# The out-projection moved into the sparse-attention block, and three of the eight final stores issued by ScalarE

**Trace summary.** The page is one execution under the profiler, slowest core; times in us unless marked ns, Lnnn a source line. Parts: engine busy times, 40 slices in busy tenths (PEclk is TensorE's granted clock), DMA queues, the critical chain, the costliest instruction groups (busy, mean ns, idle before and its releaser), DMA issues. The chain is left out here.

```text
span 1985.8 us, 27212 instructions
## 1 busy us (share of the span) xinstructions
PE 1920.5 (97%) x10461; PEld 1574.5 (79%) x10461; DVE 1125.8 (57%) x1633; ACT 731.7 (37%) x1152; POOL 181.7 (9%) x179
## 2 busy tenths in 40 slices
PE   8999999999999998999999999999988999999998
PEld 7788788888788876668888878888777788888786
DVE  6435565566435547735665553558655567777533
ACT  7442542222324436624222232424643442222322
POOL 2201020000002004401000000200141020000001
PEclk9999999999999999999999999999999999999999
DMA  7311223332323520023323322242010223322331
GB/s 240 126 45 44 75 85 100 102 95 85 106 96 82 142 80 1 1 85 106 96 85 106 98 93 95 65 117 85 11 44 2 83 77 102 110 85 85 106 96 43
DMA packets 138567, 167.73 MB, mean 84 GB/s; under 512 B 28354, under 2 KB 106727, under 8 KB 138471
## 3 DMA queue, kind: packets, MB, share of 16 engines
q1 hardware_dynamic: 138291, 166.37, 27.3%
q10 hardware_dynamic: 180, 0.05, 0.0%
HBM read 164.29 MB, written 2.10 MB: 84 GB/s over the span
## 5 line engine op out<-in xcount | busy, mean ns | idle before, releaser
L195 PE MATMUL bank<-h_hi,w_hi 128*128 128x512 f32 x2192 | 860.1, 392 | 15.1 <-DVE h_lo L1666 6.3
L196 PE MATMUL bank<-h_lo,w_hi 128*128 128x512 f32 x2192 | 853.8, 390 | 0.0
L197 PE MATMUL bank<-h_hi,w_lo 128*128 128x512 f32 x2192 | 853.7, 389 | 0.0
L142 DVE TENSOR_TENSOR w_lo<-raw,w_hi 128x1024 fp32r<-128x1024 f32 x274 | 334.4, 1236 | 561.0 <-ACT w_hi L136 560.6
L195 PEld LDWEIGHTS bank<-h_hi,w_hi 128*128 128x128 f32 x2192 | 411.8, 188 | 109.5 <-issue 13.9
L136 ACT CAST w_hi<-raw 128x1024 fp32r<-128x1024 f32 x274 | 283.9, 1047 | 575.8 <-PE bank L195 569.2
L197 PEld LDWEIGHTS bank<-h_hi,w_lo 128*128 128x128 f32 x2192 | 411.9, 188 | 86.3
L196 PEld LDWEIGHTS bank<-h_lo,w_hi 128*128 128x128 f32 x2192 | 412.0, 188 | 85.9 <-issue 2.2
L1562 ACT ACTIVATE scratch<-scratch 128x512 f32<-128x512 f32 x66 | 41.8, 633 | 250.8 <-DVE scratch L1627 250.8
L326 POOL TENSOR_TENSOR tail<-keep 128x512 f32<-128x512 f32 x7 | 9.8, 1395 | 1209.7 <-ACT keep L310 1193.6
L1627 DVE SCALAR_TENSOR_TENSOR scratch<-keep,vecs,scratch 128x512 f32<-128x512 f32 x88 | 66.2, 752 | 10.8 <-DVE scratch L1626 1.7
(11 more groups left out here) (466 smaller groups left out, 1832.0 us busy)
## 6 DMA issues: line engine op xcount, KB each, us to landing
raw<-in_w_up SPq DMA_DIRECT2D x176, 256.0 KB, 3.0
raw<-in_w_down SPq DMA_DIRECT2D x44, 512.0 KB, 3.2
raw<-in_w_ffn_up SPq DMA_DIRECT2D x88, 256.0 KB, 3.3
raw<-in_w_mix_in SPq DMA_DIRECT2D x24, 512.0 KB, 3.7
raw<-in_w_ffn_down SPq DMA_DIRECT2D x22, 512.0 KB, 3.5
raw<-in_w_mem_kv SPq DMA_DIRECT2D x16, 512.0 KB, 5.0
raw<-in_a_w_in SPq DMA_DIRECT2D x16, 512.0 KB, 3.7
raw<-in_a_w_out SPq DMA_DIRECT2D x8, 512.0 KB, 3.9
```

What stands on the lines that cost most here:

```text
L142: dve.tensor_tensor(k.w_lo[n % RING][:, :], k.raw[n % RING][:, :], k.w_hi[n % RING][:, :].bitcast(F32), ALU.subtract)\
L195: a = pe.matmul(out, sh, mh, start=first, stop=False)
L196: pe.matmul(out, sh, ml, start=False, stop=False)
L197: c = pe.matmul(out, sl, mh, start=False, stop=last)
```

**Starting point.**

| | us |
|---|---|
| median of three runs | 1992.03 |
| lowest and highest | 1991.64, 1992.54 |
| the profiled execution, its own time | 1987.48 |
| span of its trace | 1985.8 |
| TensorE busy | 1920.5 (97%) |
| VectorE busy | 1125.8 (57%) |
| ScalarE busy | 731.7 (37%) |
| GpSimd busy | 181.7 (9%) |

**Computes.**

```python
def nsa_layer_mix(h, shared, mem_k, mem_v, w_in, w_out):
    q, gates, mq = split_cols(h @ w_in, ...)
    o = nsa_attend(q, gates, *shared)        # compressed + selected + window branches, 8 heads of 64
    m = mem_attend(mq, mem_k, mem_v)         # 4 memory heads of 128, 256 keys
    return jnp.concatenate([o, m], axis=-1) @ w_out      # 1024 x 1024

def second_block(x, ...):
    ...
    x = x + (jax.nn.silu(gate) * val) @ w_ffn_down[l]
    return rmsnorm_2(x, w_norm_final)        # 512 x 1024 float32, the only output
```

**Modification.** The out-projection's streams are appended to those of the attention block, and its first chunk of matmuls is put between turned tiles 8 and 9 of the last pass. The chunks 1 to 3 of the first group follow the last memory product; the second group of banks waits for the last copies out of banks 6 and 7. SyncE streams the weight chunks from the start of the attention block. The work on the tenth score tile (the memory scores) of the first pass is set behind the first four weighings on VectorE (`lows(9)`), and behind the first turned copy on ScalarE (`exps(9)`). At the end, ScalarE issues the stores of banks 2, 5 and 0 on its own queue.

```diff
-def pe_group(k, pe, t, tiles, ..., order=tuple(range(8)), bank_free=None):
+def pe_group(k, pe, t, tiles, ..., order=tuple(range(8)), bank_free=None,
+             ready=None, chunks=range(4)):
...
-            pe.wait_ge(k.h_ready.sem, k.h_ready.at(h_from + order.index(kk) + 1))
+            pe.wait_ge(k.h_ready.sem, k.h_ready.at(h_from + (ready or order).index(kk) + 1))
...
-    for c in range(4):
+    for c in chunks:
...
-def stage_nsa(k):
+def stage_nsa(k, gain):
...
+    first = k.ring.took
+    ho = k.handoff = Handoff(k, rounded=8)
     with k.nc.Block() as blk:
+        @blk.sync
+        def _(sp):
+            stream(k, sp, first + 8)
...
+            def out_bank_free(i):
+                if i == 0:
+                    pe.wait_ge(zc_read, 8)
+                elif i == 2:
+                    pe.wait_ge(me_done, 16)
+
+            out_tiles = [feature_tile(k, m * P) for m in range(4)]
...
                     elif m == 8:
                         values_sel(j, (2, 3))
+                        if j == 3:
+                            pe_group(k, pe, 0, out_tiles, 0, bank_free=out_bank_free, ready=order, chunks=(0,))
...
             values_mem(3)
+            pe_group(k, pe, 0, out_tiles, 0, ready=order, chunks=(1, 2, 3))
+            pe.wait_ge(fin, 4)
+            pe.wait_ge(finm, 4)
+            pe_group(k, pe, 4, out_tiles)
...
-            for n in range(NB):
+            for n in range(9):
                 lows(n)
                 if n == 5:
                     coef_local(0)
             weigh_sel(0, 0)
+            lows(9)
             weigh_sel(0, 1)
...
             dve_split(k, dve, value, 6, tiles=order[6:8])
+            out_projection_dve(k, dve, ho, gain, first)
...
+            pool_sums(k, pool, ho, range(1, 4), 7)
...
-            for n in range(NB):
+            for n in range(9):
                 exps(n)
             for j in range(4):
                 for m in range(NT):
                     if (NT * j + m) % 2 == 0:
                         copy_turned(act.copy, act, j, m).then_inc(t_act, 1)
+                    if j == 0 and m == 0:
+                        exps(9)
...
             act_split(k, act, value, None, tiles=order[6:8])
+            out_projection_act(k, act, ho, gain, first)
...
-        for kk in BY_ACT:
+        for i, kk in enumerate(BY_ACT):
             act.wait_ge(k.tile_full.sem, self.turned(8 if kk == 0 else kk))
             for tt in range(4):
                 act.activation(...)
+            if i:
+                act.wait_ge(self.silu.sem, self.by_act(4 * i))
+                self.store(act, BY_ACT[i - 1])
+        act.wait_ge(self.silu.sem, self.by_act(12))
+        self.store(act, 0)
...
     def sp(self, k, sp):
-        for kk in STORES:
-            if kk in BY_ACT:
-                sp.wait_ge(self.silu.sem, self.by_act(4 * (BY_ACT.index(kk) + 1)))
-            else:
-                sp.wait_ge(k.tile_free.sem, self.by_dve(BY_DVE.index(kk) + 1))
-            sp.dma_start(...).then_inc(self.stored, 16)
+        for i, kk in enumerate(BY_DVE):
+            sp.wait_ge(k.tile_free.sem, self.by_dve(i + 1))
+            self.store(sp, kk)
         sp.wait_ge(self.stored, 128)
```

More of the change, by code:

```diff
@@ L221, in pe_chunk, with pe_group @@
     k.ring.owed = 1
-def pe_group(k, pe, t, tiles, h_from=None, aside=None, rstd_by=None, order=tuple(range(8)), bank_free=None):
+def pe_group(k, pe, t, tiles, h_from=None, aside=None, rstd_by=None, order=tuple(range(8)), bank_free=None,
+             ready=None, chunks=range(4)):
     def before(i, kk):
@@ L980, in out_projection_dve @@
     dve_sums(k, dve, ho, (4, 5))
[L983 to L1018, removed]
 GLA_ORDER = (4, 5, 6, 7, 0, 1, 2, 3)
@@ L2299, in _ @@
             act_split(k, act, value, None, tiles=order[6:8])
-    k.advance(h_rounded=8, h_ready=8)
+            out_projection_act(k, act, ho, gain, first)
+    k.advance(tile_full=8, tile_free=8, h_rounded=8, h_ready=8)
 def mixed_chunks(k, w, parts):
@@ L3267, in stage_delta @@
     k.advance(tile_full=8, tile_free=8, h_rounded=8, h_ready=8)
-BY_ACT, BY_DVE, STORES = (2, 5, 0), (1, 3, 4, 6, 7), (1, 2, 3, 5, 4, 6, 0, 7)
+BY_ACT, BY_DVE = (2, 5, 0), (1, 3, 4, 6, 7)
 class Final:
@@ L3298, in act, with store @@
                                scale=self.scale[:, tt:tt + 1]).then_inc(self.silu.sem, 1)
+            if i:
[3 more added lines that the diff above has]
+        self.store(act, 0)
+    def store(self, q, kk):
+        q.dma_start(self.out[0].rearrange("(t p) n -> p t n", p=P)[:, :, self.part(kk)], self.rows[:, :, self.part(kk)])\
+            .then_inc(self.stored, 16)
     def dve(self, k, dve, ho):
@@ L3339, in sp @@
     def sp(self, k, sp):
-        for kk in STORES:
-            if kk in BY_ACT:
-                sp.wait_ge(self.silu.sem, self.by_act(4 * (BY_ACT.index(kk) + 1)))
-            else:
-                sp.wait_ge(k.tile_free.sem, self.by_dve(BY_DVE.index(kk) + 1))
-            sp.dma_start(self.out[0].rearrange("(t p) n -> p t n", p=P)[:, :, self.part(kk)], self.rows[:, :, self.part(kk)])\
-                .then_inc(self.stored, 16)
+        for i, kk in enumerate(BY_DVE):
+            sp.wait_ge(k.tile_free.sem, self.by_dve(i + 1))
+            self.store(sp, kk)
         sp.wait_ge(self.stored, 128)
@@ L3387, in program @@
          [lambda: stage_ffn(k, a["w_up"][0], gain_of(k, "g_ffn0"), conv("conv_w0"), VEC_ROWS["conv_b0"], False, unit_gain, "g_kv"),
-          lambda: stage_nsa_in(k, a), lambda: stage_nsa(k), lambda: stage_out_projection(k, gain_of(k, "g_ffn1")),
+          lambda: stage_nsa_in(k, a), lambda: stage_nsa(k, gain_of(k, "g_ffn1")),
           lambda: stage_ffn(k, a["w_up"][1], gain_of(k, "g_ffn1"), conv("conv_w1"), VEC_ROWS["conv_b1"], False,
```

**Predicted.** Each place was priced by TensorE's idle time there, or at the end by the store transfers that follow TensorE. The sum 3.0 + 0.5 + 0.7 + 0.2 = 4.4 us off gave 1987.6 us, range 1984.5 to 1990.0.

**Effect.** Run time stayed within half a per cent, down by 0.19%.

| | before | changed |
|---|---|---|
| median of 13 runs each, us | 1992.03 | 1988.82 |
| lowest and highest, us | 1991.10, 1992.80 | 1984.84, 1990.90 |
| the profiled execution, its own time, us | 1987.48 | 1988.65 |
| span of its trace, us | 1985.8 | 1986.9 |
| mean granted clock of TensorE in it | 0.993 | 0.988 |

The ratio is 0.9981, with a 95% interval of 0.9973 to 0.999: 3.8 us less, between 2.0 and 5.4. Timed again later, the same kernel gave 1988.13 us beside 1991.84 us (0.9974, 0.9962 to 0.9986).

What follows compares the result with a forecast made beforehand.

Steps and rivals of the forecast that it cites:

- The seam: Between attention and out-projection: TensorE's 2.97 us idle is covered by two chunks of dense matmuls; 3.0 us off.
- The start of attention: TensorE's 3.89 us wait for the first weighed block shortens: 0.5 us for work order, 0.7 us counted for the clock.
- 0.7 us for the clock: Behind attention's first idle stretch: a shorter gap may avoid the 0.50 clock, worth 1 to 2 us; 0.7 us counted.
- The work-order term: At attention's start: four weighings precede the minima, but the second turn needs all eight; VectorE's 0.58 us wait saved, 0.5 us taken.
- The stores: At the program's end: transfer (7.7 us), not issue (5.97 us), ends it, and the first store starts no sooner; 0.2 us off.
- its way to the other side: Attention and later: ScalarE's store issues delay bank 0's read-out, new half-clock stretches outweigh the seam; about 1994 us; slower 0.04.

**Why the prediction held, and which steps were mis-sized.**

The measured outcome is 1988.82 us, 3.2 us under before by the medians and 3.8 us by the ratio. **Its main cause is the merged seam**, where the attention block meets the out-projection: before, TensorE stood idle for 2.97 us between the last memory product and the out-projection; with the two blocks merged it doesn't stop, and in four traces with the merge (two of the whole change, two of the merge alone) the same dense matmuls came 3.10 to 3.15 us sooner across the seam. With the merge alone the kernel took 1985.24 us and, timed again, 1985.66 us, beside 1992.10 and 1991.84 us.

**The seam, predicted 3.0 us.** Right, in mechanism and size. A delay of 2.97 us in front of TensorE was wholly on the path, since the dense stages behind it are bound by TensorE. The seam had another price that the prediction did not name: with the seam as before and only the order of the attention scores changed, half clock followed the idle time from about 860 to 863 us and cost another 1.6 us. The trace that the prediction was made from did not have it, and neither did that of the stores alone.

**The start of attention, predicted 0.5 us for the order of work and 0.7 us for the clock.** The memory scores' minima were put behind the first four of VectorE's eight weighings, so that TensorE gets its first weighed block sooner. The work-order term was right in mechanism and too small. The second weighed block came 1.0 us sooner, with the whole change and with the order alone: VectorE's saved wait of 0.58 us was counted, but the eight weighings also took less (two times 1.71 us instead of 3.68 us), and so did the joints between the instructions. In the two traces of the whole change the half clock behind the shorter idle times lasted 3.4 us instead of 6.8 us, which together makes 2.37 and 2.34 us. That the shorter idle times cause this is not shown. With the order alone the half clock lasted 6.8 us, and the whole start gave 1.43 us; that kernel took 1989.27 us beside 1992.10 us. And the merge alone, with the old order and the whole idle time of 3.89 us, had 1.0 and 1.1 us from the clock there too. The short stretch came in three of the four traces with the new order (the third is that of the whole change with TensorE held back later) and in none of the four with the old one, so a link is likely, but its size is not a fixed one.

**The stores, predicted 0.2 us.** No gain was found: with the stores alone on two queues the kernel took 1992.29 us beside 1992.10 us (ratio 1.0002, 0.9993 to 1.0011), which can't tell 0.2 us from nothing. The reading behind the term was right: the transfers take 7.7 us on one queue and on two, of 9.2 us from the first issue to the end before and of 9.5 us in the whole change, and shorter issuing (4.4 us instead of 6.0 us) doesn't shorten them. The Trainium skill, "DMA: Bandwidth & Descriptors", section "Queues, rings and completion order", says that SyncE and ScalarE each own one row of queues, with one ring on each of the same 16 DMA engines, and no DMA engine of their own. The trace agrees: the two queues' shares, 50.7% and 30.3% of 9.5 us, add up to the 7.7 us that one queue took.

**What the sum left out: the clock in later stages.** Against the trace of before, the parts add up to 5.5 us at the end of the merged block, and little of it is left at the end of the program. In both traces of the whole change TensorE ran 20.4 us at half clock in the recurrent stage, in four stretches, where the two traces of the merge alone had 13.6 us and that of the kernel before 6.8 us (worked out from the granted clock in steps of 1 us). The stage was longer by 4.3 to 4.4, 1.3 to 1.4 and 0 us in the same order, with the same longest idle times of 4.80, 2.44 and 2.13 us, and the last feed-forward stage took 1.0 us more in the whole change. The prediction had new half-clock stretches only as its way to the other side, at 1994 us. They came, and cost 5.3 us against the trace of before, more than the seam gives.

The kernel is faster all the same, because that trace is of an unusually short execution: it ran at a mean granted clock of 0.993 and 4.5 us under its kernel's median, while the timed executions of the kernel before ran at 0.989 and 0.990 on average, and those of the whole change at 0.989 and 0.991. So the timed executions of the change pay no more for half clock than those of the kernel before. Without the clock, the seam's 3.1 us and the order's 1.0 us make 4.1 us, beside 3.2 to 3.8 us measured. The forecast of 4.4 us lies near because its 0.7 us for the clock and 0.2 us for the stores, which the times don't show, were partly made up for by an order term that was 0.5 us too small. That part of the agreement is luck.

The 113 executions of this study whose clock was recorded, with one level for each kernel and one slope for all, give 0.94 us less for each 0.001 of mean granted clock, with about 1 us left over. At the same clock the whole change is 3.3 to 3.7 us under before, the merge alone 3.8 to 3.9 us, the order alone 0.8 us and the stores alone nothing. So at the same clock merge and whole differ by 0.2 to 0.6 us, no more than these estimates are uncertain by, and most of the 2.5 to 3.6 us between their medians goes with the half-clock stretches. The Trainium skill, "TensorE: Matmul & The Clock Gate", Part 1, says that the gate has two levels, half and full, and that the window in which it watches TensorE runs free and isn't reset when a kernel starts. By that page of the Trainium skill, levels of 0.50 and 1.00 and executions of one program that differ in stretches are what one should see, and they are: the stores-alone kernel and the kernel before are the same code up to the last 10 us, and had 13.6 and 6.8 us at half clock in the recurrent stage.

**What stays open.** Why the profiled executions of the whole change had the same four stretches twice, while 4 of 9 timed ones, at a clock of 0.994, seem to have escaped them. The time at which the stage is entered may pick them, but the kernel before and the one with the stores alone entered it only 0.8 us apart and differed, while the two traces of the merge alone entered it 1.5 us apart and agreed. With TensorE held back by 9.9 us ahead of the out-projection's second group the stage had 10.2 us at half clock; that delay had been meant to be 5.5 us, so it doesn't settle the question. It is also open whether the order and store parts make the merge slower at all: the means are 1987.5 us for 22 executions of the whole change and 1986.2 us for 15 of the merge alone.

**What to carry to other kernels.**

When the last data of a stage are only needed by a part of the next one, put the next stage's stream in the same block and let its early, independent chunks run over the late copies: here the idle time of the bottleneck engine at the seam was gained in full. Before two traces are compared by their spans, compare each with its own kernel's median and look at the granted clock; here the trace of before was 4.5 us shorter than its median, and subtraction gave a loss where there is a gain. Look at the mean beside the median as well, where executions fall into two groups: here two medians 2.5 us apart went with means 0.3 us apart. Before a second queue is taken for stores, see whether issuing or the transfer ends last; here it was the transfer, and a second queue gained nothing that could be measured.

**What the runs showed of the hardware.**

- The same idle time of TensorE may or may not go with half clock around or behind it. The wait of 2.44 us in the recurrent stage, which ends between 1497 and 1501 us, went with half clock in the traces of before and of the whole change (granted clock 0.91 over 1490 to 1510 us), and not in those of the merge alone (1.00 in the second). The seam's idle of 2.97 us was followed by it in one trace of three.
- Outside the last 15 us of the program, each half-clock stretch in the eight traces lasted 3.4 or 6.8 us. One of 3.4 us cost 1.0 us in the last feed-forward stage, 1.3 us near 1541 us and 1.6 us behind the seam, by the shifts across it.
- A float32 matmul of 128x512 is recorded as two and took 0.83 us (12 of them in 9.9 us), where each float32r matmul of the same shape starts 0.23 us behind the one before it.
